# Cached pages loaded with four positions to a partition instead of two

### What is the reference?

```python
def moba_sample(q, k, v, cache_k, cache_v, page_table):   # cut
    cand = cache_k[page_table[:, :n_cand * ppb]]           # ppb = 2 pages to a block, n_cand = 8 blocks
    k_mean = jnp.mean(cand.reshape(bd, n_cand, ppb, n_h, PAGE_SIZE, dh), axis=(2, 4))
    gate = jnp.einsum('bhqd,bnhd->bhqn', qh, k_mean)
    _, sel = lax.top_k(gate, n_sel)                        # n_sel = 3
    ...
    s_sel = jnp.einsum('bhqd,bhqkd->bhqk', qh, k_sel) * scale
    p = jax.nn.softmax(jnp.concatenate([s_own, s_sel], axis=-1), axis=-1)
    out = (jnp.einsum('bhqk,bhkd->bhqd', p[..., :n_own], v_own)
           + jnp.einsum('bhqk,bhqkd->bhqd', p[..., n_own:], v_sel))
```

### Which lines change?

A slot holds four pages instead of one block of two, and there are 4 slots instead of 8. Page g of a slot goes to the partitions g, g+4, g+8, ..., with four positions in a row on a partition (a run of 1 KB in DRAM and in SBUF) instead of two (512 bytes). After the transposes the two blocks of a slot are told apart by the column of the scores, no longer by the row. So the sums, maxima and biases have 64 columns instead of 32 (`SM` grows from 10 to 15 rows), the reductions run over two axes, the gate needs one matmul, and the exponentials are one for each block, 64 columns of a strided view, instead of one for each two blocks of 128 columns. The number of transposes, score matmuls and value matmuls stays; a slot is waited for, and given back, four pages at a time. ScalarE issues 4 of a sample's 16 pages of values, as before.

```diff
-    KVS = 8
+    J4 = 4
+    KVS = NPAGES // J4
-        kv = a.take(KVS, H, 2, DH)
+        kv = a.take(KVS, H, J4, DH)
-        SM = a.take(10, NB * NBLK // 2)
+        SM = a.take(15, NB * NBLK // 2)
...
-        def load_block(cache, page, s, second=False):
+        def load_page(cache, page, s, g, second=False):
             dst, arrived = (kv2, kv2_in) if second else (kv, kv_in)
-            return [(dst[half:P:2, s, :, :, :],
-                     cache[ds(page[half], 1), :, :, :].rearrange("o h (q j) d -> q (o h) j d", j=2),
-                     arrived[s]) for half in range(2)]
+            return (dst[g:P:J4, s, :, :, :], cache[ds(page, 1), :, :, :].rearrange("o h (q j) d -> q (o h) j d", j=J4), arrived[s])
+        def of_block(columns, f):
+            return columns.rearrange("p (q f g) -> p f q g", f=2, g=2)[:, f, :, :]
...
-        ACT_SLOTS = (KVS // 2 - 1, KVS - 1)
+        ACT_PAGES = [(s, g) for s in range(1, KVS, 2) for g in range(J4 // 2, J4)]
...
-            load_sequence(cache_v, NB - 1, lambda s: sp.wait_ge(v_used, (NB - 2) * NBLK + s + 1))
+            load_sequence(cache_v, NB - 1, lambda s: sp.wait_ge(v_used, (NB - 2) * KVS + s + 1))
...
-                    def turn(p, bp, q):
-                        s = 2 * p + bp
-                        if q == 0:
-                            pe.wait_ge(kv_in[s % KVS], i * 64 + 32 * (s // KVS + 1))
+                    def turn(p, jp, q):
+                        if jp == 0 and q == 0:
+                            pe.wait_ge(kv_in[p % KVS], i * 32 * J4 + 16 * J4 * (p // KVS + 1))
...
-                                                kv[:, s % KVS, 4 * q + hh, :, :].rearrange("p j d -> p (j d)"), ident[:, :])
+                                                kv[:, p % KVS, 4 * q + hh, 2 * jp:2 * jp + 2, :].rearrange("p j d -> p (j d)"), ident[:, :])
...
             def gate():
-                for first in range(2):
-                    last = same_rows(first, SM[:, 0, :], bank, slice(first * n, (first + 1) * n))
-                last.then_inc(acc_full, 1)
+                pe.matmul(acc_open()[:, 0:NB * NBLK], same[:, :], SUMS, start=True, stop=True).then_inc(acc_full, 1)
...
-                for i in range(2 * NBLK):
-                    blk, j = i // 2, i % 2
-                    s = blk
+                for i in range(KVS * J4):
+                    s, j = i // J4, i % J4
                     if j == 0:
                         pe.wait_ge((kv2_in if IN_KV2[b] else kv_in)[s], ARRIVALS[b])
...
             def sample_exp(b):
-                for m in range(NBLK // 2):
-                    at = b * NBLK // 2 + m
-                    ins = act.activation(S[:, b, m, :], S[:, b, m, :], ACT.Exp, bias=SM[:, 4, at:at + 1], scale=SCALE,
-                                         accum_out=SM[:, 5, at:at + 1])
+                for m in range(NBLK):
+                    at = b * NBLK + m
+                    scores = of_block(S[:, b, m // 2, :], m % 2)
+                    ins = act.activation(scores, scores, ACT.Exp, bias=EXPB[:, at:at + 1], scale=SCALE,
+                                         accum_out=DENS[:, at:at + 1])
...
-                    of_b = S[:, ds(i * 2 + e, 1), :, :].rearrange("p o m c -> p (o m) c")
-                    dve.tensor_reduce(SM[:, 0, ds(i * NBLK + e * (NBLK // 2), NBLK // 2)], of_b, AX.X, ALU.add)
-                    dve.tensor_reduce(SM[:, 1, ds(i * NBLK + e * (NBLK // 2), NBLK // 2)], of_b, AX.X, ALU.max)
+                    of_b = S[:, ds(i * 2 + e, 1), :, :].rearrange("p o m (q f g) -> p (o m) f q g", f=2, g=2)
+                    dve.tensor_reduce(SUMS[:, ds(i * 2 * NBLK + e * NBLK, NBLK)].rearrange("p (m f) -> p m f", f=2), of_b, AX.XY, ALU.add)
+                    dve.tensor_reduce(MAXS[:, ds(i * 2 * NBLK + e * NBLK, NBLK)].rearrange("p (m f) -> p m f", f=2), of_b, AX.XY, ALU.max)
...
-                for first in range(2):
-                    rows = slice(first * 2 * QT, (first + 1) * 2 * QT)
-                    last = dve.tensor_scalar(BIAS[rows, :].rearrange("p (b m) -> p b m", m=n),
-                                             rank[rows, :].rearrange("p (b m f) -> p b m f", m=n, f=2)[:, :, :, first],
-                                             TOPK - 0.5, NEG, ALU.is_gt, ALU.mult)
-                link(last)
+                link(dve.tensor_scalar(BIAS, rank, TOPK - 0.5, NEG, ALU.is_gt, ALU.mult))
```

More of the change, by code:

```diff
@@ L139, in hybrid_decoder_kernel @@
         HX_SIZE = KD * 2 * NT
-        AT_W = [CC * NT + KVS * H * 2 * DH, HX_SIZE, Z_SIZE - 3272 - W_SIZE]
+        AT_W = [CC * NT + KVS * H * J4 * DH, HX_SIZE, Z_SIZE - 3272 - W_SIZE]
         AT_HX0 = AT_W[0] + W_SIZE
@@ L171, in hybrid_decoder_kernel @@
         a = Area(Z, CC * NT)
-        kv = a.take(KVS, H, 2, DH)
-        kv2 = Area(ring[:, :, :].rearrange("p r n -> p (r n)")).take(KVS, H, 2, DH)
-        S = a.take(NB, NBLK // 2, P)
+        kv = a.take(KVS, H, J4, DH)
+        kv2 = Area(ring[:, :, :].rearrange("p r n -> p (r n)")).take(KVS, H, J4, DH)
+        S = a.take(NB, KVS, P)
         MIX = a.take(KD, NT)
@@ L243, in hybrid_decoder_kernel @@
         own_bias = sb("own_bias", [2 * QT, T])
-        same = sb("same", [P, 2, P])
+        same = sb("same", [P, P])
         bmask3 = sb("bmask3", [3 * NS, NB])
@@ L361, in hybrid_decoder_kernel @@
         stored = sem("stored")
+        SUMS, MAXS, BIAS, EXPB, DENS = (SM[:, 2 * i:2 * i + 2, :].rearrange("p a k -> p (a k)") for i in range(5))
+        RMAX, DEN = SM[:, 10, :], SM[:, 11, :]
+        OWN_S_ROWS, OWN_E_ROWS, OWN_P_ROWS = (SM[0:2 * QT, i, :] for i in range(12, 15))
         def from_rows(bank, j):
@@ L382, in hybrid_decoder_kernel @@
         PARTS = (slice(0, 2), slice(2, NB))
-        ACT_SLOTS = (KVS // 2 - 1, KVS - 1)
+        ACT_PAGES = [(s, g) for s in range(1, KVS, 2) for g in range(J4 // 2, J4)]
         IN_KV2 = [b % 2 == 1 and b < NB - 1 for b in range(NB)]
-        ARRIVALS = [32 * (IN_KV2[:b + 1].count(True) if IN_KV2[b] else NB + IN_KV2[:b + 1].count(False)) for b in range(NB)]
+        ARRIVALS = [16 * J4 * (IN_KV2[:b + 1].count(True) if IN_KV2[b] else NB + IN_KV2[:b + 1].count(False)) for b in range(NB)]
         block = ctx.enter_context(nc.Block())
@@ L475, in load_sequence @@
                 for s in range(KVS):
-                    if cache is cache_k or s not in ACT_SLOTS:
-                        wait(s)
-                        for dst, src, arrived in load_block(cache, page[2 * s:2 * s + 2], s, second):
+                    wait(s)
+                    for g in range(J4):
+                        if cache is cache_k or (s, g) not in ACT_PAGES:
+                            dst, src, arrived = load_page(cache, page[J4 * s + g], s, g, second)
                             sp.dma_start(dst, src).then_inc(arrived, 16)
@@ L491, in _ @@
             with sp.Fori(0, NB - 1) as i:
-                load_sequence(cache_k, i + 1, lambda s: sp.wait_ge(tr_full, i * 2 * NBLK + (TR_K + 2 * s + 2)))
-            load_sequence(cache_v, 0, lambda s: sp.wait_ge(tr_full, (NB - 1) * 2 * NBLK + TR_K + 2 * s + 2))
+                load_sequence(cache_k, i + 1, lambda s: sp.wait_ge(tr_full, i * 2 * NBLK + (TR_K + 4 * s + 4)))
+            load_sequence(cache_v, 0, lambda s: sp.wait_ge(tr_full, (NB - 1) * 2 * NBLK + TR_K + 4 * s + 4))
             sp.wait_ge(*lo[len(units_a) - 1][1])
@@ L497, in _ @@
             with sp.Fori(0, (NB - 4) // 2) as i:
[L498 to L501, removed]
+                load_sequence(cache_v, i * 2 + 2, lambda s: sp.wait_ge(v_used, i * 2 * KVS + (s + 1)))
+                load_sequence(cache_v, i * 2 + 3, lambda s: sp.wait_ge(v_used, i * 2 * KVS + (KVS + s + 1)), second=True)
+            load_sequence(cache_v, NB - 2, lambda s: sp.wait_ge(v_used, (NB - 4) * KVS + s + 1))
+            sp.wait_ge(v_used, (NB - 2) * KVS)
             load_units(len(units_a), len(units_a) + 2)
-            load_sequence(cache_v, NB - 1, lambda s: sp.wait_ge(v_used, (NB - 2) * NBLK + s + 1))
+            load_sequence(cache_v, NB - 1, lambda s: sp.wait_ge(v_used, (NB - 2) * KVS + s + 1))
             load_units(len(units_a) + 2, len(units))
@@ L553, in _ @@
             marks["own"] = n[0]
-            step(pool.memset(same[:, :, :], 0.0))
+            step(pool.memset(same[:, :], 0.0))
             for first in range(2):
                 for second in range(2):
-                    part = same[:, first, second * 2 * QT:(second + 1) * 2 * QT].rearrange("p (h j t) -> p h j t", j=2, t=T)
+                    part = same[:, second * 2 * QT:(second + 1) * 2 * QT].rearrange("p (h j t) -> p h j t", j=2, t=T)
                     for j in range(2):
@@ L778, in k_step @@
                 def k_step(i, p, last=False):
-                    def turn(p, bp, q):
-                        s = 2 * p + bp
-                        if q == 0:
-                            pe.wait_ge(kv_in[s % KVS], i * 64 + 32 * (s // KVS + 1))
-                        pe.wait_ge(tr_dve if q else tr_act, i * 2 * KVS + (TR_K // 2 + s))
```

(108 more changed lines are left out.)

### What did one profiled run look like?

The page is one execution under the profiler, slowest core; times in us unless marked ns, Lnnn a source line. Parts: engine busy times, 40 slices in busy tenths (PEclk is TensorE's granted clock), DMA queues, the critical chain, the costliest instruction groups (busy, mean ns, idle before and its releaser), DMA issues.

```text
span 1311.3 us, 21980 instructions
## 1 busy us (share of the span) xinstructions
PE 1166.7 (89%) x8700; PEld 1009.9 (77%) x8700; DVE 753.0 (57%) x1509; ACT 471.8 (36%) x789; POOL 46.1 (4%) x89
## 2 busy tenths in 40 slices
PE   5999999577887999999797998888978979999997
PEld 4997666334367999999787997665656979999995
DVE  3444555334346665643589987566865465666444
ACT  4232332421143544443455442431224344444431
POOL 3004000000000000000000001110000000000000
PEclk9899999677788999999899997877776989999998
DMA  9373999999973455545333561393002443554510
GB/s 278 99 191 102 269 283 282 257 251 290 263 224 98 129 163 171 169 149 171 110 97 99 176 176 34 109 328 104 9 8 65 129 129 124 166 161 153 168 67 36
DMA packets 259628, 206.03 MB, mean 157 GB/s; under 512 B 8232, under 2 KB 252157, under 8 KB 259487
## 3 DMA queue, kind: packets, MB, share of 16 engines
q1 hardware_dynamic: 237586, 184.83, 47.3%
q0 software_dynamic: 3472, 10.99, 2.7%
q10 hardware_dynamic: 18480, 8.96, 2.6%
HBM read 192.59 MB, written 12.17 MB: 156 GB/s over the span
## 4 chain that ended last, share of the span: by engine, by line
PE 79%; DVE 13%; ACT 2%; DMA 2%; issue 2%; SPq 1%; ACTq 1%; POOL 1%; DVEq 0%; POOLq 0%
PE acc L699 18%; PE acc L701 17%; PE acc L700 17%; PE trb L788 4%; PE scb L675 3%; PE scb L809 2%; PE scb L924 2%; DVE WHL L1539 2%; PE acc L1134 2%; DVE Z L2092 2%; PE trb L867 1%; SPq L479 1%; DVE Y L1846 1%; PE trb L1034 1%; ACT Z L1305 1%
## 5 line engine op out<-in xcount | busy, mean ns | idle before, releaser
L1203 ACT ACTIVATE WHL<-ring 128x1024 fp32r<-128x1024 f32 x224 | 221.2, 1036 | 360.0 <-PE acc L701 360.0
L1539 DVE TENSOR_TENSOR WHL<-ring,WHL 128x1024 fp32r<-128x1024 f32 x224 | 259.7, 1201 | 116.3 <-ACT WHL L1203 116.3
L699 PE MATMUL acc<-HX,WHL 128*128 128x288 f32 x928 | 282.6, 305 | 32.6 <-DVE HX L1530 19.0
L700 PE MATMUL acc<-HX,WHL 128*128 128x288 f32 x928 | 278.6, 300 | 0.0
L701 PE MATMUL acc<-HX,WHL 128*128 128x288 f32 x928 | 278.0, 300 | 0.0
L699 PEld LDWEIGHTS acc<-HX,WHL 128*128 128x128 f32 x928 | 179.6, 194 | 35.9 <-issue 31.6
L700 PEld LDWEIGHTS acc<-HX,WHL 128*128 128x128 f32 x928 | 181.3, 195 | 0.3
L701 PEld LDWEIGHTS acc<-HX,WHL 128*128 128x128 f32 x928 | 180.6, 195 | 0.0
L699 PE MATMUL acc<-G,WHL 128*128 128x288 f32 x480 | 145.3, 303 | 12.2 <-DVE G L1530 7.7
L700 PE MATMUL acc<-G,WHL 128*128 128x288 f32 x480 | 143.4, 299 | 0.0
L701 PE MATMUL acc<-G,WHL 128*128 128x288 f32 x480 | 143.1, 298 | 0.0
(11 more groups left out here) (336 smaller groups left out, 1519.4 us busy)
## 6 DMA issues: line engine op xcount, KB each, us to landing
ring<-in_l_w_in_dram SPq DMA_DIRECT2D x32, 1024.0 KB, 5.3
Z<-in_cache_k_dram SPq DMA_DIRECT2D x128, 256.0 KB, 4.5
ring<-in_l_ffn_gate_dram SPq DMA_DIRECT2D x22, 1024.0 KB, 5.4
ring<-in_l_ffn_up_dram SPq DMA_DIRECT2D x22, 1024.0 KB, 5.3
ring<-in_l_ffn_down_dram SPq DMA_DIRECT2D x16, 1024.0 KB, 5.2
Z<-in_cache_v_dram SPq DMA_DIRECT2D x60, 256.0 KB, 5.6
ring<-in_l_w_out_dram SPq DMA_DIRECT2D x12, 1024.0 KB, 7.5
ring<-in_cache_v_dram SPq DMA_DIRECT2D x36, 256.0 KB, 6.1
```

The source lines that it names most:

```text
L699: pe.matmul(out, w[:, 0, at:at + P], rhs[:, k, 0, :], start=(k == 0), stop=False)
L700: pe.matmul(out, w[:, 0, at:at + P], rhs[:, k, 1, :], start=False, stop=False)
L1203: act.activation(WHL[part_of[i]][:, i % 2, 0, half], ring[:, u % R, half], ACT.Copy).then_inc(w_hi, 1)
L1539: dve.tensor_tensor(w[:, i % 2, 1, half], ring[:, unit_of[i] % R, half], w[:, i % 2, 0, half], ALU.subtract).then_inc(w_lo, 1)
```

### How long did it take before?

| | before |
|---|---|
| median of 3 runs | 1313.0 us (1312.79 to 1313.16) |
| profiled execution: time / span | 1313.06 us / 1311.3 us |
| TensorE matmul / VectorE / ScalarE busy | 1166.7 us (89%) / 753.0 us (57%) / 471.8 us (36%) |
| chain that ended last: PE / DVE / ACT / DMA | 79% / 13% / 2% / 2% |
| DMA | 206.03 MB in 259628 packets, mean 157 GB/s |
| granted TensorE clock, mean | 0.907 |

### What was expected?

The prediction took the K stage as bound by TensorE with its copies, and ScalarE's exponentials as on the chain between the stages; +8 - 3.5 = +4.5 us gave 1317.5 us, range 1309 to 1324.

### Faster or slower?

Run time went up by 0.59%.

The change made the kernel slower: 1319.46 us (median of 9 runs, 1315.8 to 1324.17) against 1310.88 us before (9 runs, 1309.46 to 1314.46), a ratio of 1.0059 with a 95% interval of 1.0041 to 1.0078, that is +7.7 us (+5.4 to +10.2). The ratio is formed from the runs and not from the two medians, which differ by 8.6 us. Runs of one kernel spread by up to 10 us, so ratios with their intervals are used, and a difference of 1 us between two single traces is not put down to anything. The profiled execution has a span of 1317.7 us (1311.3 before) and a granted clock of 0.906 (0.907).

What follows compares the result with a forecast made beforehand.

Steps and rivals of the forecast that it cites:

- the cost of one exponential of 64 columns: ScalarE between the stages: about 336 ns at 64 columns, from 388 ns at 128 and 492 ns at 256.
- +9.2 us of ScalarE's work: Between the stages: 64 exponentials take 21.5 us against 12.3; some 1.2 us hides, so +8 us.
- the K stage would gain nothing from longer runs: K stage: bound by TensorE with its copies out of PSUM, so longer runs are worth about 0.
- the strongest way to a faster kernel: K stage paced by arrivals: 10% off some 115 us, -11 us, time about 1307 us; chance of any faster kernel 0.23.
- the 3.5 us given back: Sum of the savings set against +8 us: last sample's values, gate and bias, and cheaper DMA issues on ScalarE.
- the last sample's values: Last values are waited for: 4 MB at 312 instead of 280 GB/s, and half the descriptors, about -2 us.
- the gate and the bias: Gate needs one matmul and one copy instead of two, bias one operation instead of two: -1 us.
- cheaper DMA issues on ScalarE: ScalarE's issuing of DMA transfers gets cheaper: -0.5 us.
- 10% from the weights: Weights in 1 KB runs: about 312 GB/s at full share against 280 for 512-byte runs; a waited-for transfer gains some 10%.

### Why was the prediction right, and where a term was off?

**The main cause.** The change slows the kernel because it doubles the number of exponentials between the K and the V stage, and ScalarE is on the chain there. 64 exponentials of 64 columns at 339 ns take 21.4 us, where 32 of 128 columns at 388 ns took 12.3 us. The stretch from the first exponential to the matmul of the last denominators grew from 14.6 to 22.4 us. Both directions of the test agree: with one exponential per slot put back in the changed kernel its ratio to the kernel before was 0.9999 (0.9979 to 1.0019), and with the exponentials and their sums split in two in the kernel before, and nothing else changed, the ratio was 1.0083 (1.0057 to 1.0108).

**What the prediction had right.** It took the cost of one exponential of 64 columns from the two widths that the profile had, 388 ns at 128 columns and 492 ns at 256, as 336 ns; 339 ns was measured. It put +9.2 us of ScalarE's work down to the chain as +8 us, with 1.2 us hidden behind other engines' work; +9.1 us of work and +7.8 us on the chain were measured. The Trainium skill (ScalarE: Activation LUTs, "Rules for kernel authors") gives about 0.3 us for each ACTIVATE and 0.83 ns for each element, which is an estimate of 0.353 us at 64 columns and 0.406 at 128; the traces agree to 5%, with 0.339 and 0.388.

It also said that the K stage would gain nothing from longer runs, since its transposes wait for copies out of PSUM and not for transfers, although the DMA share there was 1.01. That held: the share fell to 0.90, and the stage took 121.5 and 122.4 us in two traces against 122.7 us. So the strongest way to a faster kernel that it named, a K stage paced by arrivals and 11 us shorter, was not there.

**What it did not look at.** The exponentials follow each other every 333 ns, about the duration of one, with an accumulator read in between. In the changed kernel (start, us, engine, line, operation):

```profile
247.29 0.34 ACT L1305 ACTIVATE Z<-Z 128x64 f32<-128x64 f32 x1
247.54 0.19 ACT L1305 ACTIVATION_READ_ACCUMULATOR Z<-Z 128x1 f32 x1
247.63 0.34 ACT L1305 ACTIVATE Z<-Z 128x64 f32<-128x64 f32 x1
```

The read starts 0.09 us before the exponential ends, and the next exponential starts 0.09 us after the read. Copies on the same engine without a read overlap each other by as much: in the kernel before, eight of 426 ns each take 2.66 us on the chain, 333 ns for each.

```profile
371.77 2.66 ACT HX L1386 x8
```

If exponentials without a read would overlap as these copies do, each read adds some 0.09 us, and the 32 reads more that the change brings are about 3 of the 7.8 us. This is an estimate from these traces; no run leaves the reads out.

**The term that was mis-sized: the 3.5 us given back.** The prediction had -2 us for the last sample's values, -1 us for the gate and the bias, -0.5 us for cheaper DMA issues on ScalarE. The gate and the bias gave 0.5 to 0.8 us: from the last score matmul to the first exponential it took 10.97 us before, and 10.20 and 10.46 us after. The issues got shorter (32 of them took 29.2 us before and 27.9 us after), but what of it reached the chain is not shown. The last sample gave less than 2 us. From the first matmul on the values of the last but one sample to the copies that follow the attention, it took 25.8 us before and 26.5 us in the kernel before with split exponentials; it took 25.0 and 25.6 us in two traces of the changed kernel, and 25.4 us in the changed kernel with its exponentials put back. That is 0.2 to 1.5 us.

The transfers did get faster. First the windows of the kernel before, then those of the changed kernel (a second trace of it); the columns are window, length, busy us (instructions) of TensorE's matmuls, its weight loads, VectorE, ScalarE and GpSimd, then granted clock, DMA share and GB/s:

```profile
358.00:364.00 6.00, 4.43 (x16) 0.39 (x12) 0.00 (x0) 0.00 (x0) 0.00 (x0) 0.52 1.19 290
364.00:370.00 6.00, 5.05 (x50) 2.26 (x50) 0.73 (x2) 0.60 (x1) 0.00 (x0) 1.00 1.10 344
```

```profile
364.00:370.00 6.00, 2.02 (x15) 0.39 (x16) 1.60 (x7) 1.59 (x6) 0.00 (x0) 0.85 1.03 337
370.00:376.00 6.00, 4.54 (x24) 0.72 (x17) 0.00 (x0) 0.00 (x0) 0.00 (x0) 0.50 1.10 351
```

Where the last cached values arrive, 290 GB/s became 337 and 351, and TensorE's last wait for them ended 16.4 us after the stretch's start in place of 20.3. But then more was left to do, at a lower clock. The chain of the kernel before (start, us, what), and that of the changed kernel (the same second trace):

```profile
366.24 1.07 PE scb L924 x8
367.30 0.84 PE scb L933 x2
```

```profile
366.14 6.48 DMA Z<-in_cache_v_dram
372.66 3.64 PE scb L921 x16
376.30 1.69 PE scb L930 x2
```

Before, 8 matmuls and the one on the new tokens were left after the last wait: 1.9 us, in a window whose clock was 1.00. After, 16 matmuls were left at a clock of 0.50, which is the 1.2 GHz level: 5.3 us. In the first trace of the changed kernel it was 8 matmuls and 3.5 us, after a wait that ended 2.3 us earlier than before.

It is tempting to put the late work down to the slots of four pages. The kernel before with split exponentials, with its slots of two pages and its short runs (300 and 294 GB/s from 364 to 376 us), speaks against it. Its last wait, too, ended 16.6 us after the stretch's start, and 16 matmuls were left, 6.3 us, at a clock of 0.50 from 370 to 376 us:

```profile
373.55 5.40 PE scb L924 x16
378.95 0.85 PE scb L933 x2
```

So when the last wait ends, and how much is left then, differs from trace to trace with slots of either size. Only the whole stretch can be compared, and why the faster transfers shorten it by no more than this stays open.

From the last exponential to the first values of the second sample it took 13.2 us before and 14.4 us after in both traces. It was 14.1 us with the exponentials put back to one per slot, and 14.8 us with only the exponentials of the kernel before split, so each part of the change alone comes with it. The matmuls on the new tokens in it took 1.05 us before and 1.9 us in the other four traces. The cause of this 1 us stays open.

**The sum.** The prediction added +8 and -3.5 to +4.5 us. The exponentials cost +7.8 us on the chain, and the whole change +7.7 us (+5.4 to +10.2), in a second series +5.8 us (+2.8 to +8.8). What the rest of the change gives back is not settled by the times. With the exponentials put back it was -0.1 us against the kernel before, within 2.6 us either way. With the exponentials split in both kernels, the changed one took 1316.95 us and the kernel before 1322.51 us in the same series: ratios of 1.0044 and 1.0083, some 5 us apart, with intervals that overlap. Single traces scatter in the same way: from the first transpose of the keys to the copies after the attention it took 255.4 us before and 254.9 us with the exponentials put back in the changed kernel, but 266.0 us with them split in the kernel before and 261.5 and 264.6 us in the changed kernel. The 3.5 us lie between.

There is some luck in the level. The forecast of 1317.5 us lies 2 us from the measured 1319.46 us, closer than +4.5 lies to +7.7 us, because it started from 1313.0 us, the median of three runs, where nine runs of the kernel before gave 1310.88 us.

### What carries over to other kernels?

A layout that makes the transfers better can multiply the small instructions elsewhere: count the instructions of each engine that is on the chain, and price them by their fixed part, which two widths in one profile give, together with any read that follows each of them. A transfer queue that is busy all the time is not yet what the stage waits for; look at what the consumer's waits name. And a faster last transfer is worth only what the work left after it lets through: compare the wait and the work behind it as one stretch, and in more than one trace, since how much is left when the wait ends was 8 matmuls in some traces here and 16 in others.

### What did the runs show of the hardware?

Transfers in runs of 1 KB moved more for the same DMA share than those in runs of 512 bytes: 287 GB/s at 0.90 against 279 GB/s at 1.01 in the K stage, which is 319 against 276 GB/s for each unit of share, or 15% more. (A share of 1 is not a ceiling: one window of the kernel before has 1.19.) The prediction had taken 10% from the weights. The partitions that a page goes to changed together with the length of the runs, and no run changes one alone. The Trainium skill (DMA: Bandwidth & Descriptors, "Specifications") puts the line rate at 512 bytes and above; here runs of 512 bytes did not yet reach the rate of runs of 1 KB.

The accumulator read after an exponential, 188 ns, overlaps the exponentials on both sides: exponential and read together have a pitch of 333 ns at 64 columns, about the exponential's own 339 ns. That does not show it to be free: copies without a read overlap each other by some 0.09 us (426 ns each, at a pitch of 333 ns).
